# Pacing row gathers behind the low parts, an earlier slot schedule, and a deeper ring for the second table

## The edit

Every gather from slot 3 on, and every gather of activations, now also waits for the low part of a tile, five gathers for three tiles. The slots from the fourth on are weighed from tile 19, one every 18/5 tiles, instead of from tile 20, one every 27/7. From tile 24 of the second table on the ring has eight places: the four more lie at the start of the arena, over activations that have been used.

```diff
-    return 20 + (i - FOUR) * 27 // 7 if i <= LAST_OVER_X else slot_tile(LAST_OVER_X) + 3 * (i - LAST_OVER_X)
+    return 19 + (i - FOUR) * 18 // 5 if i <= LAST_OVER_X else slot_tile(LAST_OVER_X) + 3 * (i - LAST_OVER_X)
...
+DEEP = 6 * RING
+def ring_place(t):
+    return t % RING if t < DEEP else (t - DEEP) % (2 * RING)
+def ring_before(t):
+    return ([x for x in range(t) if ring_place(x) == ring_place(t)] or [None])[-1]
+def ring_uses(t):
+    return len([x for x in range(t + 1) if ring_place(x) == ring_place(t)])
...
+        def ring_at(i):
+            if i < W_V or ring_place(i - W_V) < RING:
+                return ring[:, i % RING, :]
+            at = (ring_place(i - W_V) - RING) * 1024
+            return arena[:, at:at + 1024]
+        def ring_signal(i):
+            if i < W_V:
+                return ring_in[i % RING], 16 * (i // RING + 1)
+            k = ring_place(i - W_V)
+            if k < RING:
+                return ring_in[k], 16 * (W_V // RING + ring_uses(i - W_V))
+            return S[f"k_in{k - RING}_1"], 16 * (10 + ring_uses(i - W_V))
...
             for t in range(PK):
-                low_done(sp, W_V + t - RING - W_O)
-                sp.dma_start(ring[:, t % RING, :], A["v"][v_tile(t)]).then_inc(ring_in[t % RING], 16)
+                if t < RING:
+                    low_done(sp, W_V + t - RING - W_O)
+                elif ring_before(t) is not None:
+                    low_done(sp, E_V + ring_before(t))
+                else:
+                    sp.wait_ge(S["mov_low"], -(-4 * 1024 // (2 * ND)))
+                sp.dma_start(ring_at(W_V + t), A["v"][v_tile(t)]).then_inc(ring_signal(W_V + t)[0], 16)
...
+            sent = [0]
+            def behind_low_part():
+                low_done(pool, E_V + sent[0] // 5 * 3 + (0, 0, 1, 1, 2)[sent[0] % 5])
+                sent[0] += 1
             def gather_rows(x, i):
                 n = NS * x + i
                 for half in range(2):
+                    if i > 2:
+                        behind_low_part()
                     pool.indirect_dma_start(e_rows[x][slot_place(i)][:, half * 512:(half + 1) * 512], None,
...
                 n = NS * x + FOUR * b + i
+                behind_low_part()
                 pool.indirect_dma_start(e_act[:, n:n + 1], None, act_kept, bass.IndirectOffsetOnAxis(act_list[:, n:n + 1], 0))\
...
-                act.wait_ge(ring_in[(W_O + e) % RING], 16 * ((W_O + e) // RING + 1))
+                act.wait_ge(*ring_signal(W_O + e))
...
-                act.activation(w_hi[e % 2][:, :], ring[:, (W_O + e) % RING, :], ACT.Copy).then_inc(S["w_high"], 1)
+                act.activation(w_hi[e % 2][:, :], ring_at(W_O + e), ACT.Copy).then_inc(S["w_high"], 1)
...
-                dve.tensor_tensor(w_lo[e % 2][:, :], ring[:, (W_O + e) % RING, :], w_hi[e % 2][:, :].bitcast(F32), ALU.subtract)\
+                dve.tensor_tensor(w_lo[e % 2][:, :], ring_at(W_O + e), w_hi[e % 2][:, :].bitcast(F32), ALU.subtract)\
```

## The computation

```python
def one(hx):
    qq = (hx @ wq).reshape(pb, PEER_HEADS, 2, PEER_HALF)
    s = jnp.einsum('nhcd,hckd->nhck', qq, sub_keys)
    s1, i1 = lax.top_k(s[:, :, 0], PEER_TOPK)
    s2, i2 = lax.top_k(s[:, :, 1], PEER_TOPK)
    ...
    top, sel = lax.top_k(cand, PEER_TOPK)
    eidx = jnp.take_along_axis(cidx, sel, axis=-1)
    g = jax.nn.softmax(top, axis=-1)
    a = jax.nn.gelu(jnp.einsum('nd,nhkd->nhk', hx, u_tab[eidx]), approximate=False)
    w = (g * a).astype(hx.dtype)
    return jnp.einsum('nhk,nhkd->nd', w, v_tab[eidx])
```

## The kernel as it stood

| what | value |
|---|---|
| time, median of three | 1168.95 us (1165.58 to 1169.31) |
| time of the profiled execution | 1164.58 us, its span 1162.9 us |
| TensorE busy | 1131.9 us, 97% of the span |
| VectorE busy | 897.1 us, 77% |
| ScalarE busy | 605.1 us, 52% |
| GpSimd busy | 617.3 us, 53% |
| DMA | 263.64 MB, mean 227 GB/s |
| chain that ended last | TensorE 76%, GpSimd 7%, VectorE 6% |

### Profiler output for the unedited kernel

The page is one execution under the profiler, slowest core; times in us unless marked ns, Lnnn a source line. Parts: engine busy times, 40 slices in busy tenths (PEclk is TensorE's granted clock), DMA queues, the critical chain, the costliest instruction groups (busy, mean ns, idle before and its releaser), DMA issues.

```text
span 1162.9 us, 22958 instructions
## 1 busy us (share of the span) xinstructions
PE 1131.9 (97%) x8076; PEld 1076.5 (93%) x8076; DVE 897.1 (77%) x1599; ACT 605.1 (52%) x1159; POOL 617.3 (53%) x515
## 2 busy tenths in 40 slices
PE   7999999998999999999999999999999999999998
PEld 5699989996799999999999999999998889999998
DVE  6567555865587599999977788896698878888886
ACT  5445454542254454545555777775554445555552
POOL 2422134442000088777778885405388888887850
PEclk9999998999999999999999999999999999999999
DMA  7773438768575357677776676669789899999993
GB/s 248 264 241 102 130 100 299 253 207 287 162 270 181 110 162 183 161 183 174 179 186 154 161 168 164 157 209 347 273 315 318 283 311 329 329 316 330 323 373 129
DMA packets 129683, 263.64 MB, mean 227 GB/s; under 512 B 34656, under 2 KB 69024, under 8 KB 128992
## 3 DMA queue, kind: packets, MB, share of 16 engines
q1 hardware_dynamic: 90000, 208.08, 54.0%
q0 software_dynamic: 36848, 50.69, 17.5%
q10 hardware_dynamic: 2720, 3.40, 0.8%
HBM read 246.18 MB, written 20.09 MB: 229 GB/s over the span
## 4 chain that ended last, share of the span: by engine, by line
PE 76%; POOL 7%; DVE 6%; issue 4%; DMA 2%; ACT 2%; SPq 1%; POOLq 1%; ACTq 0%; DVEq 0%
PE ps L2311 27%; PE ps L2316 14%; PE ps L2386 12%; PE ps L2393 6%; POOL arena L696 3%; POOL arena L687 2%; PE ps L1857 2%; PE ps L1877 2%; POOL xT L687 2%; PE ps L2124 2%; PE ps L2021 1%; PE ps L2360 1%; PE ps L2112 1%; PE ps L1884 1%; PE ps L2129 1%
## 5 line engine op out<-in xcount | busy, mean ns | idle before, releaser
L1060 ACT ACTIVATE w_hi<-ring 128x1024 fp32r<-128x1024 f32 x280 | 296.9, 1061 | 335.5 <-issue 143.7
L1557 DVE TENSOR_TENSOR w_lo<-ring,w_hi 128x1024 fp32r<-128x1024 f32 x271 | 330.0, 1221 | 86.9 <-ACT w_hi L1060 84.6
L2311 PE MATMUL ps<-h_hi,w_hi 128*128 128x288 f32 x1088 | 294.5, 299 | 0.5 <-ACT w_hi L1060 0.5
L676 POOL DMA_INDIRECT gates<-arena x128 | 240.6, 1879 | 70.7 <-issue 46.3
L2311 PE MATMUL ps<-h_lo,w_hi 128*128 128x288 f32 x1024 | 277.0, 295 | 0.0
L2311 PEld LDWEIGHTS ps<-h_hi,w_hi 128*128 128x128 f32 x1088 | 205.1, 188 | 1.2 <-ACT w_hi L1060 1.0
L2311 PEld LDWEIGHTS ps<-h_lo,w_hi 128*128 128x128 f32 x1024 | 192.3, 188 | 0.0
L2316 PE MATMUL ps<-h_hi,w_lo 128*128 128x288 f32 x1088 | 167.3, 296 | 2.2 <-DVE w_lo L1557 2.2
L687 POOL DMA_INDIRECT arena<-in_v,aux x88 | 115.6, 1314 | 73.2 <-PE ps L2360 46.7
L2316 PEld LDWEIGHTS ps<-h_hi,w_lo 128*128 128x128 f32 x1088 | 151.6, 188 | 2.6 <-DVE w_lo L1557 2.6
L2386 PE MATMUL ps<-h_hi,w_hi 128*128 128x448 f32 x672 | 150.8, 367 | 0.0
(11 more groups left out here) (379 smaller groups left out, 2051.0 us busy)
## 6 DMA issues: line engine op xcount, KB each, us to landing
ring<-in_uT SPq DMA_DIRECT2D x128, 512.0 KB, 3.7
ring<-in_v SPq DMA_DIRECT2D x128, 512.0 KB, 5.3
ring<-in_wout SPq DMA_DIRECT2D x32, 512.0 KB, 4.2
ring<-in_wT SPq DMA_DIRECT2D x28, 512.0 KB, 5.0
gates<-aux SPq DMA_DIRECT2D x32, 256.0 KB, 6.3
ring<-in_wtok SPq DMA_DIRECT2D x8, 512.0 KB, 4.5
act_kept<-arena SPq DMA_DIRECT2D x32, 128.0 KB
aux<-gates SPq DMA_DIRECT2D x16, 256.0 KB, 4.5
```

Source lines behind the costliest of these rows:

```text
L676: pool.indirect_dma_start(gates, bass.IndirectOffsetOnAxis(rt("gi")[:, P + s:P + s + 1].bitcast(U32), 0), rt("gi")[:, s:s + 1], None, comp ...
L1060: act.activation(w_hi[e % 2][:, :], ring[:, (W_O + e) % RING, :], ACT.Copy).then_inc(S["w_high"], 1)
L1557: dve.tensor_tensor(w_lo[e % 2][:, :], ring[:, (W_O + e) % RING, :], w_hi[e % 2][:, :].bitcast(F32), ALU.subtract)\
L2311: last = pe.matmul(ps[:, bank, 0:NT], w_hi[e % 2][:, k * P:(k + 1) * P], mov[:, k, :], start=(k == 0 and mov is mov_hi), stop=False, skip_ ...
```

## Measured

The kernel now needs 1.3% more time.

The changed kernel takes 1175.61 us (median of 10 runs, 1174.33 to 1187.82) against 1163.69 us of the kernel before (median of 10, 1157.48 to 1169.31). The ratio is 1.0132, 95% interval 1.0092 to 1.0172: slower by 10.7 to 20 us. It is the quotient of the means, 1178.13 and 1162.77 us, and two of the ten runs (1186.15 and 1187.82 us) lift it; the medians differ by 11.9 us, 1.0%. The ratios of the experiments further down rest on all their runs too, not on the medians beside them. The profiled execution of the changed kernel took 1178.87 us, its span 1177.2 us.

The account below looks back on a forecast made before the run. TensorE sets the pace in the second table, losing 6.1 us to low parts late behind VectorE's wait for gathered rows. None of it won and 4 us lost: 1168.95 + 4 = 1173 us, 8 times in 10 within 1161 to 1181.

Parts of the forecast that it names:

- What bounds the stage, and how much could be won: Second table: TensorE paces at about 2.5 us a tile; at most 6 us, 0.5%, to be had from late low parts.
- The ring: Second table: four places did not starve TensorE; ScalarE's ring waits were 3.1 us, with no TensorE wait put on them.
- the burst of four extra loads around tile 23: Near 885 us: four loads of 512 KB, DMA engines already 0.92 busy, compete with the late gathers.
- The pacing: Gathers: the new wait cannot speed an issuer that is behind, unless it puts issues into VectorE's gaps.
- the other side of the prediction: Gathers: issues aligned with VectorE's gaps take 0.95 us, most of 6.1 us goes: 1164 us; faster by over 0.3%: 0.35.
- The supply is the issuer, not the bandwidth: Gathers are the scarce supply: GpSimd issues back to back, 0.95 us at best, 1.97 to 4.30 us while VectorE works.
- one to two tiles: Second table: VectorE waits more often for rows, losing 2.5 to 5 us, 4 us as the middle.
- the two distances: Slot schedule: a slot every 3.6 tiles (9.0 us) instead of 3.86 (9.7 us), against three slots in 37.7 us.

## Looking back

### Why the prediction was right, and where it was too small

**The main cause.** The slots of gathered rows were put 3.6 tiles apart (9.0 us) instead of 3.86 (9.7 us), and GpSimd, which issues six gathers a slot back to back at 1.61 to 1.63 us each (9.7 to 9.8 us), cannot supply them at that rate. VectorE works in order, so it stands before a slot whose rows have not landed, the low part of the next tile comes late, and TensorE stands too. With the new rate alone in the kernel before the ratio was 1.0105 (interval 1.0066 to 1.0144); with the whole new schedule alone 1.012 (1.0048 to 1.0192); with everything of the change but the schedule 1.0015 (0.9979 to 1.0051). The whole change has 1.0132 (1.0092 to 1.0172).

**What bounds the stage, and how much could be won.** The prediction said that TensorE paces the second table at 2.5 us a tile, that it lost 6.1 us between 880 and 940 us to late low parts, and that VectorE's wait for gathered rows was behind it. That held. The 6 us of waits can go: with the slots started one tile earlier at the old rate, TensorE had no such wait, and the ratio was 0.9971 (0.9947 to 0.9994), a gain of 0.7 to 6.2 us.

**The ring.** The prediction said that the ring of four was not what starved the stage. Right: with the ring of eight alone ScalarE waited 1.0 us for its tiles instead of 11.3 us, and the time was that of before (ratio 0.9991, interval 0.9964 to 1.0018). It also feared that the burst of four extra loads around tile 23 would delay the gathers. Nothing of the kind shows: TensorE waited 2.4 us for low parts in the same run, against 6.1 us before.

**The pacing.** It said that a new wait cannot speed an issuer that is behind. Right: GpSimd took 1.63 us a gather before and 1.61 us after, and the pacing did not hold it: it allows a gather every 3/5 of a tile, 1.50 us, and GpSimd needed more; no gather of the changed kernel waited more than the usual 0.3 us for a low part. For the same reason the other side of the prediction, issues aligned with VectorE's gaps at 0.95 us each and 1164 us in all, did not come.

**The supply is the issuer, not the bandwidth.** This was argued from issue times of 1.97 to 4.30 us. It is shown by the run that kept the new schedule, the ring and all the rows but left out 48 small gathers of activations (weighing the slots from 8 on with values left in the buffer): TensorE's waits fell from 12.7 to 2.8 us and the ratio to 0.9984 (0.9965 to 1.0002), while the DMA moved as many bytes per second and the rows took no less time from issue to landing (6.0 and 6.1 us in the median against 5.6 and 5.2 us).

**The size.** The prediction added one to two tiles, 2.5 to 5 us, without a sum behind them, and forecast 1173 us from 1168.95. The time was 1175.61 us, within the range of 1161 to 1181, but the difference is 1.0% by the medians and 1.3% by the means, not 0.3%. The term that was too small is the waiting. The prediction had the two distances, 9.0 us a slot wanted and 9.7 us before, but it read the supply only in the crowded stretch of 884 to 922 us (three slots in 37.7 us) and never over the stage. A rate that is short stays short: the rows of slot 25 are issued at 1076 us in both kernels, wanted 13.2 us later in the old one and 4.3 us later in the new, where landing takes 5.3 us in the median. VectorE's waits for rows went from 15.7 to 37.1 us and TensorE's from 6.1 to 12.7 us, out to 1103 us. Each wait also has 0.27 us on top of its length, and behind the longest, 2.88 us, eight matmuls took 3.21 us instead of 1.79 us at the lower clock of 1.2 GHz. The stage was 10.6 us longer in the profile. The base was also high: the three runs at hand had 1168.95 us, ten runs 1163.69 us, so that a forecast of +4 us landed near the right time for a difference that was some 12 to 15 us. That the time came so close is luck; on the base of ten runs the same +4 us give 1168 us.

The old trace alone would have given the order of the size. The new schedule weighs slot 21 at tile 80 instead of 85 and slot 25 at tile 94 instead of 101, which is 5 and 7 tiles of 2.51 us, 12.6 and 17.6 us earlier. In the old trace their last gathers were issued 7.5 and 13.2 us before they were weighed; less the 5.3 us to landing that is 2.2 and 7.9 us of slack. With the supply unchanged the stage has to become 12.6 - 2.2 = 10.4 us longer by slot 21, and 17.6 - 7.9 = 9.7 us by slot 25. The stage became 10.6 us longer, but the close agreement is partly luck, because the supply did change. Counted from the stage's first product, the last gather of slot 21 was issued 6.3 us earlier than before and that of slot 25 3.4 us earlier, since GpSimd came through the crowded stretch faster. The delay was therefore only 4.5 us by slot 21 and 6.7 us by slot 25. The rest fell on slots 26 and 27. They follow 3 tiles apart (7.5 us) in both schedules, while each still needs six gathers. The kernel before paid for them with the lead that it had built up: the last gathers of slot 25 were issued 13.2 us before their use and those of slot 27 9.4 us. The changed kernel had no such lead, VectorE waited 3.28 us in slot 27, and the delay behind it was 10.8 us; after that slot nothing more was lost.

### What to carry to other kernels

When a schedule of consumption is tightened, divide first: the producer's mean time per piece over the whole stage, from its timeline, against the consumer's new distance. If the producer is issuing back to back and the quotient is over one, the shortfall adds up piece by piece, and here neither a deeper buffer for other data nor a pacing wait brought it back; fewer issues did (cheaper ones were not tried). A lead that grows in the old trace (here 6.5 us at one slot and 12.2 us four slots later, from the end of the last issue to the use) is what can be spent, less the time to landing. Look at the end of the schedule too: a later part that asks for more than the supply gives may be living on that lead.

### What the runs showed of the hardware that I had not expected

GpSimd's time for an indirect DMA goes with what VectorE is doing, and parts of the pattern repeat to a hundredth of a microsecond. With 48 gathers of activations left out of the changed kernel, GpSimd's timeline (start, duration) is:

```profile
884.88 6.58 POOL L736 DMA_INDIRECT xT<-in_v,aux  x1 [0.30 <-issue]
891.77 2.02 POOL L736 DMA_INDIRECT arena<-in_v,aux  x1 [0.31 <-issue]
894.09 0.95 POOL L736 DMA_INDIRECT arena<-in_v,aux  x1 [0.31 <-issue]
```

and VectorE's in the same stretch:

```profile
884.87 1.22 DVE L1604 TENSOR_TENSOR w_lo<-ring,w_hi 128x1024 fp32r<-128x1024 f32 x1
886.00 0.62 DVE L1829 TENSOR_TENSOR h_hi<-arena,h_hi 128x448 fp32r<-128x448 f32 x1
886.54 0.69 DVE L1822 TENSOR_TENSOR arena<-arena 128x512 f32<-128x512 f32 x1
887.14 2.36 DVE L1604 TENSOR_TENSOR w_lo<-ring,w_hi 128x1024 fp32r<-128x1024 f32 x2
889.41 0.62 DVE L1829 TENSOR_TENSOR h_hi<-arena,h_hi 128x448 fp32r<-128x448 f32 x1
889.95 0.69 DVE L1822 TENSOR_TENSOR arena<-arena 128x512 f32<-128x512 f32 x1
890.55 1.28 DVE L1875 SCALAR_TENSOR_TENSOR arena<-xT,arena 128x1024 f32<-128x1024 f32 x1
891.75 1.22 DVE L1604 TENSOR_TENSOR w_lo<-ring,w_hi 128x1024 fp32r<-128x1024 f32 x1
897.18 1.28 DVE L1875 SCALAR_TENSOR_TENSOR arena<-xT,arena 128x1024 f32<-128x1024 f32 x1 [4.21 <-issue]
```

The gather that began with the chain of TENSOR_TENSOR at 884.87 us ended at 891.46 us, 0.82 us after the chain's end (889.95 + 0.69 = 890.64). The next began with the single one at 891.75 us and ended 0.82 us after it (893.79 against 892.97). The next ran while VectorE stood idle and took 0.95 us. In the kernel before, gathers between 850 and 1125 us that began under a TENSOR_TENSOR took 1.56 us on average (82 of them), the others 1.13 us (84), worked out from the two timelines; the 21 that began while VectorE stood idle took 0.94 or 0.95 us each. A chain does not always hold a gather to its end: the one of 4.30 us in the kernel before (from 887.93 us) ended at 892.23 us, 0.82 us after a TENSOR_TENSOR but inside the next one (891.35 to 892.58 us). The Trainium skill, page "SBUF — State Buffer", section "Who interferes with whom", says that a `tensor_tensor` with both inputs in SBUF contends with GpSimd's reads over a shared pair of ports, whose loser stands until the other is done; the trace agrees in kind. The same section says that a probe did not see `tensor_tensor` stall a DMA; here the issue of indirect DMAs was longer beside it, and the measurement decides. That the port is the reason was not tested here by a run of its own. It would make GpSimd's supply depend on VectorE's load: the three gathers above show the same instruction at 6.58, 2.02 and 0.95 us.
